# Attention-branch gates computed during the attention part, and a six-tile first routing part

### Which function is being tuned?

```python
def _rmsnorm(x, g):
    y = x * lax.rsqrt(jnp.mean(x * x, axis=-1, keepdims=True) + EPS)
    return y * g
...
h = jnp.concatenate([meta, x], axis=1)                  # (8, 2064, 1024)
u = _rmsnorm(h, norm1_g)
q, c, iq, ik, iw, pv, gates = jnp.split(u @ w_in, split_at, axis=-1)   # 512|128|256|32|8|512|2048
c = _rmsnorm(c, kv_norm_g)
q_abs = jnp.einsum('bthd,chd->bthc', q, w_uk)
# per block of 128 queries: indexer score = sum_h iw * relu(iq . ik), keys of later
# 64-row chunks shut out, the 256 best keys kept; softmax over them with the latents c
attn = _sparse_attention(q_abs, iq, iw * IDX_SCALE, c, ik, w_uv, 256)  # (8, 2064, 512)
pool = _multiscale_pool(pv, w_pool, pool_scale)                        # (8, 2064, 512)
g_attn, g_pool = jnp.split(jax.nn.sigmoid(gates), 2, axis=-1)
merged = g_attn * (attn @ w_branch_attn) + g_pool * (pool @ w_branch_pool)
h = h + merged @ w_out
# 32 experts in 4 groups of 8, hidden 256: best group, its two best experts, silu gate
h = h + _hier_moe(_rmsnorm(h, norm2_g), ...)
return _rmsnorm(h, final_norm_g)[:, 16:]
```

### What was edited?

With `AHEAD = 4` all 32 attention gates (4 weight groups of 8) are computed in the attention stage. For each group GpSimd loads a slab of 256 gate columns of `w_in` into one buffer. For each of the 8 steps on it TensorE makes the 8 matmuls in two pieces of 4 (`gm`), ScalarE writes tanh(x/2) in 32 bits to `gout` (`gx`), and SyncE's queue stores 256 KB to DRAM (`go`). In the gates stage those 256 KB are loaded back, four buffers deep, and VectorE forms (g + 1) times the branch and later halves it while adding; the attention-gate matmuls, their sigmoids and their weight loads are gone from there. The first `dt` piece of the pooling branch, and its last copies, wait for the last store. Conversions are planned every 4.8 us and not every 6.0, and 84 of the 96 lie in the attention stage. The first routing part has six tiles, the second ten; the order of the tiles (`WALK`) and the places of the first part's pieces between the tiles are adapted. In the slices of code for one part, `NH` (8) becomes `nj` (6 or 10), which isn't shown.

```diff
     add(('gw',), ('POOL',), 4.0, -500, [('sd', SC_LAST[NT - 1] // 4)])
     add(('bw',), ('POOL',), 2.0, -500, [('fin', 12), ('sd', SC_LAST[NT - 1] // 4)])
+    columns_read = [('cmm', 16)] + [('iq', g, b) for g in range(2) for b in range(4)]
+    for u in range(8 * AHEAD):
+        k = u // 8
+        rk = GATE_FROM + GATE_STEP * u
+        if u % 8 == 0:
+            add(('gs', k), ('POOL',), 0.8, -500, columns_read if k == 0 else [('gm', u - 1, 1)], lag=14.0)
+        add(('gm', u, 0), ('PE',), 0.87, rk, [('gs', k)] + ([('gm', u - 1, 1)] if u else [('ex', 0)]), banks=one)
+        add(('gm', u, 1), ('PE',), 0.87, rk, [('gm', u, 0)])
+        add(('gx', u), ('ACT',), 0.6, rk, [('gm', u, 1)] + ([('go', u - 2)] if u >= 2 else []), frees=[('gm', u, 0)])
+        add(('go', u), ('SP',), 0.3, rk, [('gx', u)], lag=6.0)
...
+AHEAD = 4
+GATE_FROM, GATE_STEP = 0.0, 3.5
...
-CV_FROM, CV_EVERY = 80.0, 6.0
-CONV_FRONT = 72
+CV_FROM, CV_EVERY = 80.0, 4.8
+CONV_FRONT = 84
...
+        gslab = carve_at('R1', 25088, BF16, [P, KC, 256])
...
+        gout = [carve('R4', F32, [P, 512]), carve_at('R1', 29184, F32, [P, 512])]
...
+                elif kind == 'go':
+                    u = key[1]
+                    done(w, 'gx', u)
+                    sp.dma_start(out=gate_d[u], in_=gout[u % 2]).then_inc(d_go[u % 2], 16)
...
+                    pool.dma_start(out=gslab, in_=win_p[:, :, 1448 + 256 * k:1448 + 256 * (k + 1)]).then_inc(d_gs, 16)
...
         def load_gates(pool, grp):
-            pool.dma_start(out=wgA2[grp % 2], in_=win_p[:, :, 1448 + 256 * grp:1448 + 256 * (grp + 1)]).then_inc(d_wg[grp % 2], 16)
+            if grp >= AHEAD:
+                pool.dma_start(out=wgA2[grp % 2], in_=win_p[:, :, 1448 + 256 * grp:1448 + 256 * (grp + 1)]).then_inc(d_wga, 16)
             pool.dma_start(out=wgP2[grp % 2], in_=win_p[:, :, 2472 + 256 * grp:2472 + 256 * (grp + 1)]).then_inc(d_wg[grp % 2], 16)
...
+                elif kind == 'gx':
+                    u = key[1]
+                    done(w, 'gm', u, 1)
+                    w.wait_ge(d_go[u % 2], 16 * (u // 2))
+                    act.activation(out=gout[u % 2], in_=banks[BANKS_OF[('gm', u, 0)][0]][:, 0:512], func=AF.Tanh,
+                                   scale=0.5).then_inc(out_act.sem, 1)
...
+                elif kind == 'gm':
+                    u, half = key[1:]
+                    w.wait_ge(d_gs, 16 * (u // 8 + 1))
+                    bk, = claim(key) if half == 0 else BANKS_OF[('gm', u, 0)]
+                    n4, b = u // 4 % 2, u % 4
+                    for kc in range(4 * half, 4 * half + 4):
+                        last = pe.matmul(banks[bk][:, 0:512], lhsT=gslab[:, kc, 128 * n4:128 * n4 + 128],
+                                         rhs=uT[:, kc, 16 + 512 * b:528 + 512 * b], start=(kc == 0), stop=(kc == KC - 1))
+                    last.then_inc(filled.sem, 1)
...
-        WALK = list(range(12, 16)) + list(range(8, 12)) + list(range(0, 8))
+        WALK = list(range(12, 16)) + [10, 11, 8, 9] + list(range(0, 8))
+        PART_LOW, PART_SIZE = (10, 0), (6, 10)
+
+        gate_in = [carve_at('R1', 32768 + 2048 * i, F32, [P, 512]) for i in (0, 1, 4, 5)]
+
+        def is_ahead(t):
+            return t < 8 * AHEAD
+
+        def products(t):
+            return 4 * t - min(t, 8 * AHEAD)
+
+        def sigmoids(t):
+            return 2 * t - min(t, 8 * AHEAD)
...
         def sp_gates(sp, w):
             attend_ended(w)
+            for k in range(2):
+                w.wait_ge(d_go[k], 16 * 4 * AHEAD)
+            for t in range(min(4, 8 * AHEAD)):
+                sp.dma_start(out=gate_in[t], in_=gate_d[t]).then_inc(d_ga[t], 16)
             for t in range(4):
                 load_h(sp, t)
             sp.dma_start(out=rbias[:, 0:4], in_=bgr_d.partition_broadcast(128)).then_inc(d_rc, 16)
             sp.dma_start(out=rbias[:, 4:36], in_=ber_d.partition_broadcast(128)).then_inc(d_rc, 16)
+            for t in range(4, 8 * AHEAD):
+                w.wait_ge(s_mul, 3 * (t - 4) + 1)
+                sp.dma_start(out=gate_in[t % 4], in_=gate_d[t]).then_inc(d_ga[t % 4], 16)
...
-                for i, wt in ((0, wgA2[grp % 2]), (1, wgP2[grp % 2])):
-                    w.wait_ge(s_sig, 2 * (t - 2) + 1 + i)
+                if not is_ahead(t):
+                    w.wait_ge(d_wga, 16 * (grp - AHEAD + 1))
+                    w.wait_ge(s_sig, sigmoids(t - 1) - 1)
                     for kc in range(KC):
-                        last = pe.matmul(banks[set_ + 2 + i][:, 0:512], lhsT=wt[:, kc, n4 * 128:(n4 + 1) * 128],
+                        last = pe.matmul(banks[set_ + 2][:, 0:512], lhsT=wgA2[grp % 2][:, kc, n4 * 128:(n4 + 1) * 128],
                                          rhs=uT[:, kc, c0:c0 + 512], start=(kc == 0), stop=(kc == KC - 1))
                     last.then_inc(s_gate, 1)
+                w.wait_ge(d_wg[grp % 2], 16 * (grp // 2 + 1))
+                w.wait_ge(s_sig, sigmoids(t - 1))
+                for kc in range(KC):
+                    last = pe.matmul(banks[set_ + 3][:, 0:512], lhsT=wgP2[grp % 2][:, kc, n4 * 128:(n4 + 1) * 128],
+                                     rhs=uT[:, kc, c0:c0 + 512], start=(kc == 0), stop=(kc == KC - 1))
+                last.then_inc(s_gate, 1)
...
         def act_gates(act, w):
             attend_ended(w)
             for t in range(len(GATES)):
                 w.wait_ge(s_mul, 3 * (t - 1))
-                w.wait_ge(s_gate, 4 * t + 3)
-                act.activation(out=sA[t % 2], in_=banks[4 * (t % 2) + 2][:, 0:512], func=AF.Sigmoid).then_inc(s_sig, 1)
-                w.wait_ge(s_gate, 4 * t + 4)
+                if not is_ahead(t):
+                    w.wait_ge(s_gate, products(t) + 3)
+                    act.activation(out=sA[t % 2], in_=banks[4 * (t % 2) + 2][:, 0:512], func=AF.Sigmoid).then_inc(s_sig, 1)
+                w.wait_ge(s_gate, products(t + 1))
                 act.activation(out=sP[t % 2], in_=banks[4 * (t % 2) + 3][:, 0:512], func=AF.Sigmoid).then_inc(s_sig, 1)
 
         def dve_gates(dve, w):
             attend_ended(w)
             for t, (grp, n4, b) in enumerate(GATES):
-                nn = 2 * grp + n4
-                for i, s_ in ((0, sA[t % 2]), (1, sP[t % 2])):
-                    w.wait_ge(s_sig, 2 * t + 1 + i)
-                    dve.tensor_tensor(out=s_, in0=s_, in1=banks[4 * (t % 2) + i][:, 0:512], op=ALU.mult).then_inc(s_mul, 1)
+                nn, ahead = 2 * grp + n4, is_ahead(t)
+                if ahead:
+                    w.wait_ge(d_ga[t % 4], 16 * (t // 4 + 1))
+                    w.wait_ge(s_gate, products(t) + 1)
+                    w.wait_ge(s_mul, 3 * (t - 1))
+                    dve.scalar_tensor_tensor(out=sA[t % 2], in0=gate_in[t % 4], scalar=1.0, in1=banks[4 * (t % 2)][:, 0:512],
+                                             op0=ALU.add, op1=ALU.mult).then_inc(s_mul, 1)
+                else:
+                    w.wait_ge(s_sig, sigmoids(t) + 1)
+                    dve.tensor_tensor(out=sA[t % 2], in0=sA[t % 2], in1=banks[4 * (t % 2)][:, 0:512],
+                                      op=ALU.mult).then_inc(s_mul, 1)
+                w.wait_ge(s_sig, sigmoids(t + 1))
+                dve.tensor_tensor(out=sP[t % 2], in0=sP[t % 2], in1=banks[4 * (t % 2) + 1][:, 0:512],
+                                  op=ALU.mult).then_inc(s_mul, 1)
                 w.wait_ge(s_mul, 3 * t + 2)
-                dve.tensor_tensor(out=mergedT[:, nn, 512 * b:512 * (b + 1)], in0=sA[t % 2], in1=sP[t % 2],
-                                  op=ALU.add).then_inc(s_mul, 1)
+                dve.scalar_tensor_tensor(out=mergedT[:, nn, 512 * b:512 * (b + 1)], in0=sA[t % 2],
+                                         scalar=0.5 if ahead else 1.0, in1=sP[t % 2], op0=ALU.mult,
+                                         op1=ALU.add).then_inc(s_mul, 1)
...
-        FIRST_CUTS = (0, 5, 10, 15, 20, 27, 36, 48, 48, 48)
+        FIRST_T = 8
+        FIRST_CUTS = (0, 5, 10, 15, 21, 25, 30, 38, 39, 43, 43, 43, 43)
...
-                if t >= NH + 3:
-                    first_routing(dve, w, FIRST_CUTS[t - NH - 3], FIRST_CUTS[t - NH - 2])
+                if t >= FIRST_T:
+                    first_routing(dve, w, FIRST_CUTS[t - FIRST_T], FIRST_CUTS[t - FIRST_T + 1])
...
-                if t >= NH + 3:
-                    pe_first_routing(pe, w, FIRST_CUTS[t - NH - 3], FIRST_CUTS[t - NH - 2])
+                if t == 12:
+                    pe_ranks(pe, w, 0)
+                elif t == 15:
+                    pe_first_places(pe, w, 0, 7)
+                elif t == 17:
+                    pe_first_places(pe, w, 7, 2 * PART_SIZE[0])
             pe_ranks(pe, w, 1)
```

More of the change, by code:

```diff
@@ L652, in build @@
         d_xt = sems("d_xt", 4)
+        d_wga, d_ga = sem("d_w_gate_attn"), sems("d_gate_in", 4)
+        d_gs, d_go = sem("d_gate_slab"), sems("d_gate_out", 2)
         d_conv, d_wg = sems("d_convert", CONV_DEEP), sems("d_w_gate", 2)
@@ L694, in build @@
                 t_ = moved
```

(57 more changed lines are left out.)

42 lines of the change are left out of this document (20 added, 22 removed).

### What did one profiled run look like?

How to read it: one execution, slowest core, us unless ns; L and a number is a source line. 1 busy time by engine, 2 the same in 40 slices (tenths; PEclk the granted TensorE clock), 3 DMA queues, 4 the chain that set the end, 5 groups by cost and what they waited for, 6 DMA issues and landing times.

```text
span 1177.4 us, 23205 instructions; the slowest of 8 cores (1157.4 to 1177.4 us)
## 1 busy us (share of the span) xinstructions
PE 878.1 (75%) x7679; PEld 478.2 (41%) x7679; DVE 716.0 (61%) x1231; ACT 622.5 (53%) x929; POOL 440.0 (37%) x809
## 2 busy tenths in 40 slices
PE   2789866678776788899899999896387888877000
PEld 1454322224333334456344444453275666654000
DVE  3677799999999988634243443457523333333795
ACT  3778699878887865666222222464043433332343
POOL 1325777545555687510111100121143443432122
PEclk9999999979999978999899999998588988998555
DMA  7625565665556699891699990563089999995993
GB/s 163 153 73 78 84 97 90 91 89 90 91 90 97 101 118 115 111 146 21 117 125 116 115 169 7 180 251 117 22 279 319 324 310 331 338 334 184 305 390 157
DMA packets 67723, 188.08 MB, mean 160 GB/s; under 512 B 11384, under 2 KB 23928, under 8 KB 61456
## 3 DMA queue, kind: packets, MB, share of 16 engines
q0 software_dynamic: 44720, 87.38, 44.9%
q1 hardware_dynamic: 18272, 86.57, 22.7%
q10 hardware_dynamic: 4608, 12.58, 2.7%
HBM read 223.51 MB, written 88.08 MB: 265 GB/s over the span
## 4 chain that ended last, share of the span: by engine, by line
PE 40%; issue 16%; DVE 16%; DMA 13%; POOL 8%; ACT 6%; POOLq 0%; DVEq 0%; ACTq 0%; another core or an unknown queue 0%; SPq 0%
DVE R L1177 9%; DMA R<-u_rows,R 7%; PE pd L1487 5%; PE ps L1487 5%; PE pd L1971 4%; DMA R<-y_rows 3%; PE ps L1988 3%; PE pd L1476 2%; PE pd L1481 2%; PE pd L1850 2%; ACT R L1024 2%; PE pd L1388 2%; POOL R L864 2%; POOL R L871 2%; DMA R<-w_in 2%
## 5 line engine op out<-in xcount | busy, mean ns | idle before, releaser
L1177 DVE TENSOR_SCALAR_CACHE_REDUCE R<-R 128x1296 bf16<-128x1296 f32 (+13 forms) x225 | 312.3, 1426 | 31.6 <-POOL R L871 29.8
L1057 ACT ACTIVATE R<-pd 128x1024 bf16<-128x1024 f32 x152 | 153.4, 1021 | 55.7 <-PE pd L1393 50.7
L1024 ACT ACTIVATE R<-pd 128x800 bf16<-128x800 f32 (+14 forms) x176 | 140.3, 839 | 13.4 <-PE pd L1350 12.4
L2085 DVE COPY R<-ps 128x512 f32<-128x512 f32 x64 | 44.2, 690 | 124.8 <-PE ps L1988 110.0
L864 POOL TENSOR_SCALAR R<-R 128x1 f32<-128x1 f32 x225 | 73.9, 329 | 117.2 <-DVE R L1177 112.3
L1350 PE MATMUL pd<-R 128*128 128x400 bf16 (+14 forms) x352 | 92.1, 365 | 31.4 <-ACT R L1024 28.1
L1971 PE MATMUL pd<-R 128*128 128x192 bf16 x1024 | 102.6, 257 | 8.0 <-issue 8.0
L1506 DVE TENSOR_TENSOR R<-R,pd 128x512 f32<-128x512 f32 x64 | 43.9, 688 | 103.8 <-ACT R L1496 71.6
L1971 PEld LDWEIGHTS pd<-R 128*128 128x128 bf16 x1024 | 90.1, 103 | 30.1 <-issue 22.9
L871 POOL TENSOR_SCALAR R<-R 128x1 f32<-128x1 f32 x225 | 86.4, 384 | 36.9 <-POOL R L864 33.9
L1388 PE MATMUL pd<-R 128*128 128x512 bf16 x304 | 94.6, 394 | 2.1 <-ACT R L1024 1.9
(11 more groups left out here) (261 smaller groups left out, 1590.8 us busy)
## 6 DMA issues: line engine op xcount, KB each, us to landing
R<-expert_bf SPq DMA_DIRECT2D x32, 1024.0 KB
R<-x SPq DMA_DIRECT2D x32, 512.0 KB, 5.5
expert_bf<-w_eg POOLq DMA_DIRECT2D x32, 512.0 KB, 6.9
expert_bf<-w_eu POOLq DMA_DIRECT2D x32, 512.0 KB, 6.7
expert_bf<-w_ed POOLq DMA_DIRECT2D x32, 512.0 KB, 7.9
R<-expert_bf SPq DMA_DIRECT2D x32, 512.0 KB
R<-y_rows SPq DMA_DIRECT2D x16, 1024.0 KB, 28.2
out<-R ACTq DMA_DIRECT2D x16, 512.0 KB, 9.9
```

Of the source, the lines that this page charges most:

```text
L1024: act.activation(out=relu_buf(n)[:, :, 0:c1 - c0], in_=src[:, :, 0:c1 - c0], func=AF.Relu).then_inc(relu.sem, 1)
L1057: act.activation(out=pT[g % 3], in_=v3(doubles[BANKS_OF[('lg', g)][0] // 2][:, 0:1024], 128), func=AF.Exp, scale=ATTN_SCALE).then_inc(expe ...
L1177: dve.tensor_scalar(out=junk2[JUNK[p]][:, 0:S], in0=score3[BUF[p]][:, PAD:PAD + S], scalar1=mids[:, n - 1:n], scalar2=None, op0=ALU.is_ge, ...
```

### How long did it take before?

| | us |
|---|---|
| median of three timed executions (1184.02 to 1192.78) | 1185.33 |
| profiled execution, time | 1179.0 |
| profiled execution, span of the slowest core (cores 1157.4 to 1177.4) | 1177.4 |
| TensorE busy | 878.1 (75%) |
| VectorE busy | 716.0 (61%) |
| ScalarE busy | 622.5 (53%) |
| GpSimd busy | 440.0 (37%) |

### Did it help?

New time over old: 1.0479, so slower.

The changed kernel is slower: its median is 1243.06 us against 1185.33 us, ratio 1.0479 (95% interval 1.0419 to 1.0538), some 58 us. The prediction was 1158 us, with a range of 1134 to 1180.

The account below looks back on a forecast made before the run. The prediction took TensorE alone to bound the gates stage, and VectorE the attention stage from 200 to 400 us. Its terms summed as 1185 - 55 (gates) + 25 (attention) + 3 (DMA waits) = 1158 us, range 1134 to 1180.

Parts of the forecast that it names:

- forecast to lose 55 us: Gates stage: bound by TensorE alone, it loses 256 of 512 gate matmuls at 0.214 us each, 55 us.
- the allowance of 3 us for waits on DMA: Gates stage: DMA, already full at share 1.04, also carries 8.4 MB of gates against twelve conversions fewer; 3 us of waits.
- forecast to grow by 25 us: Attention stage: idle TensorE time absorbs a little over half of the 55 us of moved matmuls; the stage grows 25 us.
- The prediction's strongest way to a slower kernel: Attention stage: full DMA delays GpSimd's queue and search steps, VectorE starves; 65 us longer, about 1198 us; slower, chance 0.07.
- The routing with six and ten tiles: Routing: ten-tile second part lengthens the exposed end about 2 us; the earlier first part gives about as much back.

### Why was the prediction wrong?

The main cause of the 58 us is that the change sends its gates through DRAM while the conversions of expert weights, made faster by the same change, keep the DMA engines full, and that engines with a fixed order of work must wait for those transfers. With 84 of the 96 conversions left out and all else of the change in place, attention ended at 570.5 us instead of 637.7, the gates stage took 122.6 us instead of 146.6, and the time was 1143.54 us, ratio 0.9631 (0.9606 to 0.9656) to the kernel before, where the changed kernel has 1.0479. That is 91 us of the two stages' 784. The kernel before was not run without its conversions, so this shows what the change loses beside them and not what it would be worth in their absence.

- The gates stage was forecast to lose 55 us, as TensorE alone bound it and 256 of its 768 matmuls went. The matmuls did go, but the stage lost only 24 us (170.9 to 146.6). The step that failed is the allowance of 3 us for waits on DMA, beside a share that I had read as 1.04: it came to 31 us. On the slowest core VectorE waited 56 us for gate loads and TensorE 12 us for weights. A stage with two bounds, TensorE at 60.00 of 60 us and DMA at 1.04, gets shorter only as far as both shrink. With the conversions at the old pace, which leaves 24 of them to this stage as before, and the gate matmuls gone it took 170.3 us: what DMA then had to bring, the gate loads with it, took as long as all the matmuls had. With 12 conversions it took 146.6, with none 122.6.
- The attention stage was forecast to grow by 25 us, the part of 256 matmuls and 32 ScalarE operations that TensorE's idle time would not take up. That term was right for what it counted: with the conversions at the old pace and 30 of the 32 stores left out the stage grew by 21 us, with the stores in and the old pace by 24. What failed is that the term was the whole growth. The conversions every 4.8 us and not 6.0, the stores and the slabs together brought the DMA share from 200 to 400 us from 0.61 to 0.97, a store of 256 KB from 5.5 us (old pace) to 12.5, and the stage's growth to 79 us.
- The two costs don't add, they feed each other. The stores cost 3 us at the old pace (579.5 to 582.6, less than the cores differ among themselves) and 30 at the faster one (607.9 to 637.7); the faster pace cost 18 us without the change and 55 with it. The pace also changes the planned order of instructions, so the 18 and the 55 us hold that too; the 30 us of the stores and the 67 us of the conversions left out come from one and the same order. Neither alone makes the kernel 58 us slower.
- The prediction's strongest way to a slower kernel named the right resource and the wrong path: it had GpSimd's queue wait on conversions, with attention 65 us longer and 1198 us in all. In the changed kernel GpSimd waited for no conversion in the attention stage on any core, and with the faster conversions alone VectorE was still busy 190 of 200 us and attention ended only 18 us later. The wait sat on ScalarE: the tanh of a gate needs one of two output buffers, each freed by a store. ScalarE stood 41.5 us in ten such waits, up to 10.3 us each, with the exponentials and relus of the attention behind it; TensorE waited for ScalarE, GpSimd for TensorE, and VectorE's counts 56.8 us for GpSimd, where they had waited 16.7 before. Leaving out 30 of the 32 stores gave 30 us back, which bears this path out. That way got a chance of 0.07, though the row with the DMA share of 0.91 from 400 to 520 us lay open.
- The routing with six and ten tiles was forecast to change nothing. It took 117.3 us after 117.1, and that step was right.

Why a small store suffers so much from transfers in another queue: it lands in 2.0 us beside hardly any conversion, in 5.5 with one conversion planned every 6.0 us, in 12.5 with one every 4.8. The Trainium skill, page "DMA: Bandwidth & Descriptors", section "Queues, rings and completion order", says that each DMA engine takes turns between the queues it has work for, a packet at a time. By that rule a store of few packets doesn't pass the conversions but waits behind one of their packets at every turn. The three landing times agree in direction; no run here shows the turns themselves.

Left open: why the faster conversions alone end attention 18 us later, how much of the 12 us by which attention still grows without conversions is TensorE's work, and how fast the kernel before would be without conversions. Deeper buffers for the stores were not tried.

### What carries over to other kernels?

Before work is moved to another stage by way of DRAM, read the DMA share of both stages as a bound of its own, beside the busiest engine: a stage at 1.00 on TensorE and 1.04 on DMA gave back nothing of TensorE's 55 us while its conversions stayed, and 24 us with twelve of them gone. A latency in a hand-made schedule (here 6 us for a store, which took 2.0, 5.5 or 12.5) holds only at the load for which it was set; where an engine with a fixed order must wait for a store, give that wait more buffers or keep the background traffic down in the same stretch. When one change moves both foreground and background traffic, test them apart and together, because their costs need not add; and where the schedule is computed, keep its order fixed in such a test.

### What did the runs show of the hardware?

I hadn't expected the DMA path to be so near its end before the change. DMA queues from 200 to 400 us (packets, MB, share of the 16 engines), before, with the faster conversions alone, and with the change:

```profile
DMA packets 7019, 18.65 MB, mean 93 GB/s; under 512 B 576, under 2 KB 1088, under 8 KB 6994
...
q0 software_dynamic: 6322, 17.80, 59.0%
```

```profile
DMA packets 8223, 22.19 MB, mean 111 GB/s; under 512 B 677, under 2 KB 1181, under 8 KB 8199
...
q0 software_dynamic: 7561, 21.41, 97.3%
```

```profile
q0 software_dynamic: 9395, 19.29, 88.8%
q1 hardware_dynamic: 3087, 5.62, 8.2%
```

The software queue's MB rose by 20% (17.80 to 21.41) and its share by 65% (59.0% to 97.3%): the same transfer holds the engines longer when more are under way, so a share can't be scaled with the traffic.

Nor does the traffic alone set how long a store takes. The same stretch with the change and with the change at the old pace (core 6):

```profile
DMA packets 12503, 25.17 MB, mean 126 GB/s; under 512 B 931, under 2 KB 4003, under 8 KB 12482
...
expert_bf<-w_eg POOLq DMA_DIRECT2D x12, 512.0 KB, 20.1
```

```profile
DMA packets 13153, 26.06 MB, mean 130 GB/s; under 512 B 984, under 2 KB 4179, under 8 KB 13127
...
expert_bf<-w_eg POOLq DMA_DIRECT2D x11, 512.0 KB, 7.8
```

The changed kernel moved no more here, and started 35 conversions against 33, where the faster conversions alone had started 42: GpSimd was itself late. But it had entered the stretch more loaded, with a DMA share of 0.81 from 60 to 200 us against 0.57, and each conversion took 19 to 20 us instead of 8. By these rows some 3.4 conversions were under way at a time with the change and 1.3 at the old pace (an estimate: 35 times 19.5 us and 33 times 8.1 us, over 200 us), and the store landed in 12.5 us and 5.5. It is the number of transfers in flight that went with the wait, not the GB/s.

And 93 to 111 GB/s looks like little beside the 310 to 338 GB/s of the expert stage on the page before. But the counted bytes of a conversion are the 512 KB that it writes, and it also reads 1024 KB of 32-bit weights from DRAM. Three times the software queue's MB is then an estimate of the DRAM traffic in the 200 us: 267 GB/s before (3 x 17.80 MB) and 321 GB/s with the faster conversions, the latter in the range of the expert stage, whose loads are counted once. So it may be DRAM and not the engines that was full; no run tells these two apart. The Trainium skill, page "HBM Reference", section "Specifications (TRN2)", gives about 358 GB/s for each core when both cores of a domain stream; the 310 to 338 GB/s seen here stay under it, but one slice near the end of the page before shows 390 GB/s, which does not.
